# Hybrid RG-LRU / Fourier backbone on eight cores: recurrence in pairs of steps, and another layout and order of the modulation blocks

**Profiler page.** How to read it: one execution, slowest core, us unless ns; L and a number is a source line. 1 busy time by engine, 2 the same in 40 slices (tenths; PEclk the granted TensorE clock), 3 DMA queues, 4 the chain that set the end, 5 groups by cost and what they waited for, 6 DMA issues and landing times.

```text
span 4441.5 us, 55610 instructions; the slowest of 8 cores (4421.8 to 4441.5 us)
## 1 busy us (share of the span) xinstructions
PE 4056.0 (91%) x20144; PEld 1861.8 (42%) x20144; DVE 2104.2 (47%) x2357; ACT 1849.6 (42%) x2266; POOL 496.7 (11%) x579
## 2 busy tenths in 40 slices
PE   5767999999997899999998789999999679999997
PEld 2333544444443354444443344444444235444443
DVE  3577535232248943523236873432323895352323
ACT  2677323212169822412237952331314993242111
POOL 1132110010102111000011111001010001100100
PEclk9878999999998999999999899999999899999999
DMA  8498534465727544346556554535653105344654
GB/s 160 44 97 78 95 42 76 64 115 80 122 32 75 56 92 65 59 68 124 71 99 68 56 97 47 85 53 68 127 69 81 15 1 101 42 78 60 92 97 86
DMA packets 567993, 337.15 MB, mean 76 GB/s; under 512 B 305712, under 2 KB 551472, under 8 KB 564656
## 3 DMA queue, kind: packets, MB, share of 16 engines
q0 software_dynamic: 549760, 255.89, 46.9%
q1 hardware_dynamic: 17968, 77.70, 4.8%
HBM read 555.58 MB, written 33.82 MB: 133 GB/s over the span
## 4 chain that ended last, share of the span: by engine, by line
PE 85%; ACT 5%; issue 4%; DMA 3%; DVE 2%; POOL 0%; ACTq 0%; DVEq 0%; POOLq 0%
PE ps_all L459 85%; DMA scr<-ada_w 2%; ACT W L980 1%; ACT L980 1%; DMA RG<-ada_w 1%; ACT W L967 1%; ACT X L980 1%; DVE X L1125 0%; ACT H L899 0%; ACT W L918 0%; DVE ps_all L1142 0%; ACT L967 0%; ACT W L956 0%; ACT scrb L875 0%; DVE W L1312 0%
## 5 line engine op out<-in xcount | busy, mean ns | idle before, releaser
L459 PE MATMUL ps_all<-H,RG 128*128 128x512 bf16 x4608 | 1018.1, 379 | 0.0
L459 PE MATMUL ps_all<-H,X 128*128 128x512 bf16 x3776 | 862.9, 383 | 2.8 <-DVE W L1332 2.5
L459 PEld LDWEIGHTS ps_all<-H,RG 128*128 128x128 bf16 x4608 | 450.9, 98 | 543.7
L459 PE MATMUL ps_all<-W,X 128*128 128x512 bf16 x1920 | 527.0, 420 | 152.6 <-ACT W L980 140.0
L1360 DVE TENSOR_TENSOR W<-scr,ps_all 128x512 bf16<-128x512 f32 x352 | 241.5, 687 | 831.2 <-PE ps_all L459 825.3
L459 PEld LDWEIGHTS ps_all<-H,X 128*128 128x128 bf16 x3776 | 372.9, 99 | 461.2 <-issue 27.7
L1026 ACT ACTIVATE scr<-ps_all 128x512 f32<-128x512 f32 x352 | 207.0, 590 | 631.1 <-PE ps_all L459 631.0
L459 PE MATMUL ps_all<-W,RG 128*128 128x512 bf16 x2112 | 466.3, 379 | 0.0
L1007 ACT ACTIVATE scr<-ps_all,plt 128x512 f32<-128x512 f32 x256 | 175.8, 688 | 581.6 <-PE ps_all L459 581.6
L1343 DVE TENSOR_TENSOR scr<-scr,ps_all 128x512 f32<-128x512 f32 x256 | 174.7, 687 | 500.1 <-PE ps_all L459 500.1
L459 PE MATMUL ps_all<-W 128*128 128x512 bf16 x1728 | 408.5, 383 | 0.0
(11 more groups left out here) (99 smaller groups left out, 3817.9 us busy)
## 6 DMA issues: line engine op xcount, KB each, us to landing
RG<-ffn_w_in POOLq DMA_DIRECT2D x64, 1024.0 KB, 12.9
scr<-ada_w POOLq DMA_DIRECT2D x176, 256.0 KB, 6.4
RG<-ffn_w_out POOLq DMA_DIRECT2D x48, 704.0 KB, 9.4
xs<-X SPq DMA_DIRECT2D x12, 2048.0 KB, 8.5
X<-xs SPq DMA_DIRECT2D x12, 2048.0 KB, 10.0
X<-xT SPq DMA_DIRECT2D x8, 2048.0 KB, 19.2
X<-w_in POOLq DMA_DIRECT2D x64, 256.0 KB, 6.9
W<-ffn_w_in POOLq DMA_DIRECT2D x16, 1024.0 KB, 10.7
```

Source lines behind the costliest of these rows:

```text
L459: return self.nc.tensor.matmul(self.p.ps.t[:, b, c0:c1], lhsT=lhsT, rhs=rhs, start=start, stop=stop)
```

**Starting point.**

- median of 3 runs: 4441.74 us (4441.38 to 4707.42)
- profiled execution, its own time: 4442.52 us
- its span, slowest core (core 7): 4441.5 us
- spans of the eight cores: 4421.8 to 4441.5 us
- mean granted TensorE clock of the cores: 0.965 to 0.970
- TensorE busy, matmuls: 4056.0 us, 91%
- VectorE busy: 2104.2 us, 47%
- ScalarE busy: 1849.6 us, 42%
- GpSimd busy: 496.7 us, 11%
- chain of waits that ended last: TensorE 85%, ScalarE 5%, issue 4%, DMA 3%, VectorE 2%
- blocks of ada_w, in the page's list of DMA issues: 176 of 256.0 KB, 6.4 us to landing

**Task.**

```python
def adaln_params(c_silu, ada_w, ada_b):
    mod = c_silu @ ada_w + ada_b                 # (1024) x (1024 x 6144)
    return [m[:, None, :] for m in jnp.split(mod, 6, axis=-1)]

def rglru_direction(x, wa, ba, wx, bx, lam, h0, reverse):
    r = sigmoid(einsum('blhd,hde->blhe', xh, wa) + ba)
    i = sigmoid(einsum('blhd,hde->blhe', xh, wx) + bx)
    log_a = -8 * r * softplus(-lam)
    a = exp(log_a)
    b = sqrt(-expm1(2 * log_a)) * (i * x)        # then h = a * h + b along the sequence
    ...

def block(x, mod, h0_f, h0_b, on_grid, ...):
    shift1, scale1, gate1, shift2, scale2, gate2 = mod
    h = rmsnorm(x, norm1_g) * (1.0 + scale1) + shift1
    z = h @ w_in + b_in
    x_r, y_r, x_f = z[..., :1024], z[..., 1024:2048], z[..., 2048:2560]
    g_a, g_b = split(sigmoid(z[..., 2560:]))
    x_r = depthwise_conv(x_r, conv_w, conv_b)    # 4 taps
    rec = forward scan + backward scan, with their own gates
    out_a = (rec * gelu(y_r)) @ w_lru_out
    out_b = fourier_mix(x_f, on_grid) @ w_fnet_out
    x = x + gate1 * ((g_a * out_a + g_b * out_b) @ w_out)
    h2 = rmsnorm(x, norm2_g) * (1.0 + scale2) + shift2
    x = x + gate2 * ((silu(u) * v) @ ffn_w_out)  # u, v = h2 @ ffn_w_in, 1024 -> 2 x 2816
```

**Change tried.**

- The recurrence goes through the channel tiles; the two directions of a tile are issued together. The gates, tanh and exp of both come first, and then both square roots. VectorE finishes both steps of a tile while the next tile's gates are made.
- a and the gated input have three buffers each. The scans write their states over the gated input. Which squares are ScalarE's is a new list (6 of 16 a layer; 7 before).
- Of the y projection, channel tiles 5 to 7 are made inside the recurrence, with their GELUs. Before it, x_r is issued in another order, and ScalarE mixes its evictions with the modulation of h.
- A block of ada_w is 256 rows by 512 columns; it was 1024 rows by 128 columns. It is summed in PSUM over four blocks, and the blocks are spread over TensorE's order. They came together at the end of a step.
- The weights of the Fourier input go to the two x_r slots, and the load of the second y slab is issued after the one for x_r.

```diff
     def a(self, s):
-        return self.wf(B_A + s % 2 * 8192, T)
+        i = s % 16 % 3
+        return self.X[:, 10240:10240 + T] if i == 2 else self.wf(B_A + i * 8192, T)
     def om(self, s):
         return self.wf(B_OM + s % 2 * 8192, T)
     def ib(self, s):
-        o = 8192 + s % 2 * 2048
-        return self.X[:, o:o + T]
-    def hs(self, d):
-        o = 12288 + d * 2048
+        o = (14336, 8192, 12288)[s % 16 % 3]
         return self.X[:, o:o + T]
...
-def beside(hd, st):
-    out = []
-    if hd < 3:
-        out += [("xr" if st < 2 else "conv", hd + 1, st % 2, q) for q in range(NQ)]
-    else:
-        out += [("xf", 0, 0, st * 4 + i) for i in range(4)]
-    return out
+def beside(c):
+    hd, cc = c // 2, c % 2
+    if hd == 3:
+        return [("xf", 0, 0, cc * 8 + i) for i in range(8)]
+    return [("conv" if cc else "xr", hd + 1, c2, q) for c2 in range(2) for q in range(NQ)]
+def gelus(c):
+    return [(5 + c // 2, q) for q in range(NQ)] if c in (1, 3, 5) else []
+def squared_on_act(c, d):
+    return c > 5 or c in (2, 4) and d == 0
...
-        for c in range(8):
+        for c in range(5):
...
     def xf_group(self, l, tt, among):
         p = self.p
         if tt == 0:
-            self.landed(("xf", l), "xf")
-        w = p.slot("xf")
+            for i in range(2):
+                self.landed(("xf", l, i), "xr%d" % i)
         g = self.bank(("xf", l, tt), among)
         for k in range(8):
-            ins = self.mm(g.b, p.H[:, k, tt * 128:(tt + 1) * 128], w[:, k * QW:(k + 1) * QW], k == 0, k == 7)
+            w = p.slot("xr%d" % (k // 4))[:, k % 4 * QW:k % 4 * QW + QW]
+            ins = self.mm(g.b, p.H[:, k, tt * 128:(tt + 1) * 128], w, k == 0, k == 7)
...
     def first(self, l):
         if l:
-            for i in range(2):
-                self.landed(("y", l, i), y_slot(l, i))
-            for c in range(8):
+            for c in range(5):
+                if c % 4 == 0:
+                    self.landed(("y", l, c // 4), y_slot(l, c // 4))
                 for q in range(2):
                     self.y_group(l, c, q, LOW)
                     self.squares(0)
             self.landed(("xr", l, 0), xr_slot(l, 0))
-            for cc in range(2):
-                for q in range(NQ):
+            for q in range(NQ):
+                for cc in range(2):
                     self.xr_group(l, 0, cc, q, LOW)
-            for c in range(8):
+            for c in range(5):
                 for q in (2, 3):
                     self.y_group(l, c, q, LOW)
         for cc in range(2):
...
-    def ada_block(self, l, al, j):
-        p = self.p
+    def ada_block(self, l, blocks):
+        p = self.p
+        if not blocks:
+            return
+        al, j = blocks.pop(0)
+        first = self.nada == ada_before(l, 0)
+        last = self.nada + 1 == ada_before(l + 1, 0)
         i = self.nada % 4
         self.pe.wait_ge(p.s_adaw[i], (self.nada // 4 + 1) * 16)
         self.nada += 1
         g = p.ps.at[("mod", l)]
-        col = ada_col(l, al, j)
-        for k in range(8):
-            ins = self.mm(g.b, p.scr_b[i][:, k * 128:(k + 1) * 128], p.csb[:, k:k + 1], k == 0, k == 7, col, col + 1)
+        for kk in range(2):
+            k = j % 4 * 2 + kk
+            for jj in range(4):
+                col = ada_col(l, al, j // 4 * 4 + jj)
+                c0 = kk * QW + jj * 128
+                ins = self.mm(g.b, p.scr_b[i][:, c0:c0 + 128], p.csb[:, k:k + 1], first and kk + jj == 0,
+                              last and kk * 4 + jj == 7, col, col + 1)
         ins.then_inc(p.s_ada, 1)
     def recurrence(self, l):
@@ -635,30 +654,43 @@
         if l + 1 < L:
             self.hold(("mod", l), 7, p.s_mod, mod_at(2 * l + 2))
         self.gates_r(l, 0, 0)
-        for hd in range(4):
-            if hd < 3:
+        for c in range(8):
+            hd, st = c // 2, c % 2 * 2
+            if c % 2 == 0 and hd < 3:
                 self.landed(("xr", l, hd + 1), "xr%d" % ((hd + 1) % 2))
-            for st in range(4):
-                todo = beside(hd, st)
-                self.gate("gi", l, hd, st, 0)
-                self.group_beside(l, todo[0])
-                self.gate("gi", l, hd, st, 1)
-                self.group_beside(l, todo[1])
-                self.group_beside(l, todo[2])
-                if st < 3:
-                    self.gates_r(l, hd, st + 1)
-                self.group_beside(l, todo[3])
-                for al, j in ada_jobs(l, hd, st):
-                    self.ada_block(l, al, j)
-                if st == 3 and hd < 3:
-                    self.gates_r(l, hd + 1, 0)
+            todo = beside(c)
+            blocks = ada_jobs(l, hd, st) + ada_jobs(l, hd, st + 1)
+            self.gate("gi", l, hd, st, 0)
+            self.group_beside(l, todo[0])
+            self.ada_block(l, blocks)
+            self.gate("gi", l, hd, st, 1)
+            self.ada_block(l, blocks)
+            self.group_beside(l, todo[1])
+            self.group_beside(l, todo[2])
+            self.ada_block(l, blocks)
+            self.gates_r(l, hd, st + 1)
+            self.ada_block(l, blocks)
+            self.group_beside(l, todo[3])
+            self.group_beside(l, todo[4])
+            self.ada_block(l, blocks)
+            self.gate("gi", l, hd, st + 1, 0)
+            self.gate("gi", l, hd, st + 1, 1)
+            self.ada_block(l, blocks)
+            for w in todo[5:]:
+                self.group_beside(l, w)
+                self.ada_block(l, blocks)
+            for m, q in gelus(c):
+                self.y_group(l, m, q, FILL)
+            if c < 7:
+                self.gates_r(l, (c + 1) // 2, (c + 1) % 2 * 2)
+            self.ada_block(l, blocks)
...
-        for c in range(8):
-            for i in (2 * c, 2 * c + 1):
-                self.modulate(2 * l, 2 + i // 8, i % 8)
-            self.gelu(l, c, 0)
-            self.gelu(l, c, 1)
-        for cc in range(2):
-            for q in range(NQ):
+        todo = [("y", c, q) for c in range(5) for q in range(2)] + [("xr", cc, q) for q in range(2) for cc in range(2)]
+        for i in range(16):
+            self.modulate(2 * l, 2 + i // 8, i % 8)
+            if i > 1:
+                kind, c, q = todo[i - 2]
+                if kind == "y":
+                    self.gelu(l, c, q)
+                else:
+                    self.xr(l, 0, c, q)
+        for q in (2, 3):
+            for cc in range(2):
                 self.xr(l, 0, cc, q)
-        for c in range(8):
+        for c in range(5):
             for q in (2, 3):
                 self.gelu(l, c, q)
...
-        for hd in range(4):
-            for st in range(4):
-                s = (l * 4 + hd) * 4 + st
-                cc, d = st // 2, st % 2
-                pidx = d * 8 + hd * 2 + cc
-                if s > 1:
-                    self.act.wait_ge(p.s_scan, s - 1)
+        self.act.wait_ge(p.s_tmp, tile_at(2 * l, 3, 7))
+        for c in range(8):
+            todo = beside(c)
+            for d in range(2):
+                i = c * 2 + d
+                s = l * 16 + i
+                pidx = d * 8 + c
+                hd, st = c // 2, c % 2 * 2 + d
+                if i > 2:
+                    self.act.wait_ge(p.s_scan, s - 2)
                 self.tanh("gr", l, hd, st, p.a(s), p.derv(l, D_HBA + pidx))
-                if st:
-                    self.evict_beside(l, beside(hd, st - 1)[3])
                 self.freed(("gr", l, hd, st, 0))
                 self.freed(("gr", l, hd, st, 1))
                 act.activation(out=p.a(s), in_=p.a(s), func=AF.Exp, bias=p.derv(l, D_KKH + pidx),
                                scale=p.derv(l, D_KKH + pidx)).then_inc(p.s_exp, 1)
-                if hd == 3 or st == 3:
-                    if s > 1:
-                        self.act.wait_ge(p.s_a2, s)
+                if squared_on_act(c, d):
+                    self.act.wait_ge(p.s_scan, s - 1)
+                    self.act.wait_ge(p.s_a2, s)
                     self.act.wait_ge(p.s_exp, s + 1)
                     act.activation(out=p.om(s), in_=p.a(s), func=AF.Square).then_inc(p.s_a2, 1)
+                for w in todo[3:5] if d else todo[0:1]:
+                    self.evict_beside(l, w)
+                if i > 2 and d:
+                    self.act.wait_ge(p.s_both, l * 8 + c)
+                if i > 2 and d == 0:
+                    self.act.wait_ge(p.s_rec, l * 8 + c - 1)
                 self.tanh("gi", l, hd, st, p.ib(s), p.derv(l, D_HBX + pidx))
-                for w in beside(hd, st)[:3 if st < 3 else 4]:
+                for w in todo[5:6] if d else todo[1:3]:
                     self.evict_beside(l, w)
+            for d in range(2):
+                s = l * 16 + c * 2 + d
                 self.act.wait_ge(p.s_a2, s + 1)
                 act.activation(out=p.om(s), in_=p.om(s), func=AF.Sqrt, bias=p.q25t[:], scale=-0.25).then_inc(p.s_om, 1)
+            for w in todo[6:]:
+                self.evict_beside(l, w)
+            for m, q in gelus(c):
```

(130 more changed lines are left out.)

1 line of the change is left out of this document (added).

**After the run.** The edit saved 1.7% of the run time.

| | before | changed kernel |
|---|---|---|
| the runs compared | 4439.09 to 4441.74 us | 4364.39 and 4365.36 us |
| profiled execution, its own time | 4442.52 us | 4364.39 us |
| its span | 4441.5 us | 4363.4 us |
| ratio | | 0.9829, interval 0.9801 to 0.9858 |
| granted TensorE clock, means of the cores | 0.965 to 0.970 | 0.969 to 0.972 |

The kernel is 1.7% faster: 77 us between the medians of the runs compared, 78 us between the profiled ones. That is within 2%, and 140 us had been forecast.

The account below looks back on a forecast made before the run. ScalarE and VectorE, feeding each other, were taken to bound the recurrence of layers 1 to 3, and the modulation blocks the first layer's. Gains of 83 + 56 + 9 - 8 = 140 us gave 4300 us, between 4235 and 4350.

Parts of the forecast that it names:

- because the recurrence has idle TensorE time for them: Dense stretch ahead of the recurrence: 12 y-projection groups move into it, 20.8 us off in each of four layers, 83 us.
- the waits for the modulation weights: First layer's recurrence: longer ada_w pieces, blocks apart, remove nearly all 87.3 us of waits; 296 to about 240 us, 56 gained.
- The pairing, 9 us in layers 1 to 3: Recurrence of layers 1 to 3: pairing steps halves square-root table trips; stage falls to 234 us, about 3 us a layer.
- the two scans in a row: End of the recurrence, before the Fourier stage: VectorE gets two scans of 4.484 us in a row.
- The 8 us given back at the start of layers: Start of each layer: later y load and fewer matmuls to hide norms behind lose about 2 us a layer.
- The opposite case: Recurrence: ScalarE and VectorE take turns, 36 us a pair, stage 288 us, total 4504 us; chance of over 2% slower 0.03.
- The clock: Recurrence of layers 1 to 3: nothing was counted for the clock of 0.90.

**Why the prediction was wrong.**

It forecast faster by 140 us, and the kernel got 77 us faster. The main cause of the gain is that TensorE hardly waits any more for the modulation weights, ada_w, in the first layer (87.3 us of such waits before, 5.5 after). The main cause of the shortfall is that the part of the y projection that was moved into the recurrence was worth 11 us instead of 83. The sum had four terms: 83 us for moving part of the y projection, 56 for the waits on the modulation weights, 9 for issuing the two directions of a channel tile as a pair, and 8 given back at the start of layers.

- **The step that failed: "because the recurrence has idle TensorE time for them".** Twelve groups of the y projection, 20.8 us of matmuls a layer, were said to leave the dense stretch and to cost nothing in the recurrence, 83 us in all. The first half is right: the stretch from the FFN's end to the first tanh fell from 78.5 to 61.3 us. The second is not. With all y groups put back ahead of the recurrence, and everything else of the change kept, the kernel took 4375.5 us against 4364.4: the move is worth 11 us and not 83. Inside the recurrence it costs 12.3, 12.1, 14.4 and 16.9 us in the four layers (224.7, 223.5, 226.0, 217.4 us without them, 237.0, 235.6, 240.4, 234.3 with them).
- **Why the idle time was not free.** TensorE was idle for a quarter of the stage because it waited for its gates to be read, and that idle time was not spread evenly. The tiles of the recurrence come in two kinds. In one, TensorE makes the convolution beside the gates (busy 18.6 of 27.6 us), in the next the x_r projection. The y groups were put at the end of the first kind, just ahead of the next tile's gates, and so they run at the start of the second kind, where TensorE is busy 32.4 of 35.7 us. There the three engines work as a ring: TensorE's gates, ScalarE's tanh, exp and square root, VectorE's product and scan, and then the buffers for the next tanh; VectorE's waits in that tile are for tanh and exp, and these waited for TensorE. Those tiles take 35.7, 34.4 and 32.6 us in the third layer; without the y groups 30.0, 30.2 and 27.9. With one matmul of eight left in these groups (the rest of that part of the projection left out) the kernel took 4330.8 us, and the recurrences were 6 to 10 us shorter: about 31 of the 56 us go with TensorE's matmuls. The rest stays with their GELUs, the table loads and the three banks of PSUM that they share with the x_r and convolution groups, and was not split further.
- **A longer wait at that place costs time.** With Identity in place of these GELUs, ScalarE had 12 table loads fewer, and the kernel was 9 us slower. The 12 had stood in ScalarE's idle time. In each of the 12 tiles behind y groups another load had moved from behind the first tanh to the place between the gates and that tanh, and TensorE waited 1.28 us longer for it, 15 us in all. So this run says nothing against a cost of the table loads in the changed kernel. With the next gates ahead of the y groups and the GELUs behind the next tile's first exp, the kernel took 4428 us, and TensorE waited for a GELU behind its third y group.
- **The main cause of the measured gain: the waits for the modulation weights, 56 us forecast.** The size was about right. With the y groups put back, the second layer's first tanh came 50.3 us earlier than before the change on core 5 and 58.0 us on core 7, out of 55.7 and 69.7 us that these cores gained to the end. But the text gave it to longer pieces and to order together. Order is the main part: five blocks in a row met four buffers, and in each of the first layer's 16 steps TensorE waited for the fifth. Order alone, in the kernel before, took the waits for ada_w from 87.3 to 9.2 us and brought that tanh 33.5 and 38.3 us earlier; waits for tanh took the place of a part (45.0 us instead of 3.3). The layout alone left 76.4 us of these waits and brought the kernel about 6 us; the changed kernel with the old layout took 4364.4 us in its fastest run, the same as with the new. Both together, with one step at a time as before, brought the tanh 39.2 and 44.5 us earlier, so that 11 to 14 us of the first layer's gain came with the rest of the change, the pairing and its buffers. So the 56 us were near the mark, but about a fifth of what was measured has a cause that this term did not name.
- **The pairing, 9 us in layers 1 to 3: about right in size, as what is left of larger terms.** The forecast had nothing for the stretches behind the recurrence, so that is in part luck. With the y groups put back, the recurrences took 223.5, 226.0 and 217.4 us up to the first Fourier matmul against 234.5, 233.7 and 230.3, 8 to 13 less, but from the second layer's first tanh to the end the kernel gained only 5.4 us on core 5 and 11.7 on core 7. The rest went to the stretches behind the recurrence, and 1 us a layer to the start. VectorE's two scans, sum and product at the end hold the Fourier stage's first copies: TensorE waited 27.2 us in four waits for them (5.8 us in three waits before). The text named the two scans in a row and put no price on them. It also took the stage for 237 us, in a window that left out the fill; from the first tanh it was 249.3. The first VectorE product comes 25.7 us after the first tanh, 12.8 before the change. Of table loads 13 a layer came off, 11 had been forecast, and ScalarE has 10 us less to do, not 6.
- **The 8 us given back at the start of layers.** Ahead of the recurrence 17.2 us were saved of 20.8, 3.6 lost a layer: in the third layer TensorE waited 1.09 us for a GELU and 0.80 for h, where it ran through before, and 0.79 for the convolution's eviction. That was 2 us in the forecast, the right kind and somewhat small.
- **The opposite case** (ScalarE and VectorE taking turns at 36 us a tile, 4504 us) did not come about. Single tiles reached 35.7 us, but for TensorE's sake, and only three in eight are long.
- **The clock.** In the recurrences of layers 1 to 3 the granted clock stayed where it was (0.89 to 0.92, 0.89 to 0.91 before), and nothing had been counted for it. In the first layer's recurrence, whose clock the forecast did not mention, it rose from 0.80 to 0.91. With the blocks' layout alone it was 0.81 there and with their order alone 0.88, so it rose where TensorE no longer stood waiting for the weights. What it is worth was not measured apart. A scale for it: with both block changes and no pairing, the second layer's recurrence took 237.5 us on core 5 at a clock of 0.80 and 231.4 us on core 7 at 0.92. (All of these are means of stretches, between TensorE's two levels of 1.2 and 2.4 GHz.)

**What to carry to other kernels.**

Idle time of an engine inside a ring of three engines need not be room for more work. Ask where in the ring the work lands, and take the busy share tile by tile: in the changed kernel TensorE's is 68% in one tile and 91% in the next. Where blocks of a stream come in bursts longer than the number of buffers, look there first: here each burst of five into four buffers made TensorE wait about 5 us for the fifth, in either layout. Spread the burst, and only where it is longer than the buffers; in the layers where it was not, the spread recurrences took 2 to 8 us longer. Ask of a table load whether the engine is idle at its place anyway. Price what a reordering leaves at the end of a stage, as the next stage starts behind it.

**What the runs showed of the hardware.**

- With the new layout of the modulation blocks alone, the packets of the weight queue in the first layer fell from 92,809 to 33,650 for about the same bytes and the queue's share of the DMA engines from 78.4% to 56.9%, with 6 us of 4441 to show for it. The other way round, with the old layout in the changed kernel, a DMA share of 0.96 instead of 0.70 in the first layer cost nothing in the fastest run (4364.4 us with either), as the blocks stood apart.
- Every table load took 1.283 us, which is also the figure of the Trainium skill's page "ScalarE: Activation LUTs", section "What ACT_TABLE_LOAD costs". That section adds about 1.38 us of drain for every switch, and here the trace differs: at 2365.27 us a load follows the activation that ended at 2365.25, and the next starts at 2366.57, 0.02 us behind it. The measurement decides: a switch cost 1.3 us here.
- Taking 12 table loads away on balance, with Identity for the GELUs inside the recurrence, made the kernel 9 us slower. Those that went had stood in ScalarE's idle time; 12 others moved from behind a tanh to the place between TensorE's gates and that tanh, and made TensorE wait 1.28 us longer each time, which is the length of a load.
- In one run, the same recurrence of the same program (both block changes, no pairing, second layer) had TensorE busy for 195.0 us at a granted clock of 0.80 on core 5 and for 173.9 us at 0.92 on core 7. It took 237.5 and 231.4 us: most of the 21 us went into waits that were there anyway.
